# Preparation and recurrence of a hybrid decoder block: all gate rows loaded at once, the value convolution fed from an SBUF copy, and the recurrence's first tables and weights loaded inside the preparation

## The edit

The diff, cut to its core. The decay rows of all eight tiles are loaded by one burst into the memory that later holds the systems (`lt_all`), and the subtraction, the mask and the exponential work there in place. ScalarE copies each PSUM bank of a value block to `plain` (with three columns of the half before ahead of it); the convolution is then three VectorE operations over 512 columns from `plain`, and TensorE may write the bank again once the copies and the scaling are done. A new allocation `early` outlives `prepare`: it holds the tables of four chunks and ring slot 0. Its loads are issued inside `prepare`, at three places of the order. The solve starts 6 dense steps later and is spread over 88 instead of 92.

```diff
@@ the order of the side work
-SOLVE_WAIT, SOLVE_TICKS, MERGE_WAIT, CROSS_AT = 18, 92, 8, 12
+SOLVE_WAIT, SOLVE_TICKS, MERGE_WAIT, CROSS_AT, EARLY_V = 24, 88, 8, 12, 8
...
     side("solved")
+    side("early")
+    dense(4)
+    side("early_solved")
+    dense(len(UNITS) * KD - EARLY_V - emitted[0])
+    side("early_values")
     dense(1 << 20)
@@ prepare: memory
+plain = ph.sb("plain", [P, 2, W_EXTRA - 1 + HALF])
-    q_dec = ph.sb("q_dec", [P, PAIRS, QW])
-    g_rows, decay = ph.sb("g_rows", [P, 2, HEADS, CHUNK]), ph.sb("decay", [P, 2, HEADS, CHUNK])
+    q_dec = g.early[:, 5].rearrange("p (b n) -> p b n", b=PAIRS)
+    decay = lt_all[:, 0:TILES * HEADS * CHUNK].rearrange("p (t h i) -> p t h i", t=TILES, h=HEADS)
@@ prepare: SyncE
         def load_rows(t):
-            if t >= 2:
-                sp.wait_ge(less_done, t - 1)
             for c, half in enumerate(halves):
                 src = d["gcum"][c].rearrange("(h t) i -> t h i", h=HEADS)[t]
-                sp.dma_start(g_rows[half, t % 2], ...).then_inc(ld_g[t % 2], 16)
+                sp.dma_start(decay[half, t], ...).then_inc(ld_g[t], 16)
...
             elif kind == "key" and index[0] == 0:
...
-                for t in range(2):
+                for t in range(TILES):
                     load_rows(t)
-            elif kind == "diff" and index[0] + 2 < TILES:
-                load_rows(index[0] + 2)
...
             elif kind == "solve_start":
...
+                sp.wait_ge(tile_done, TILES)
                 sp.dma_start(lt_all[:, 0:CHUNK * CHUNK], d["systems"]...).then_inc(ld_s, 16)
+            elif kind == "early":
+                sp.wait_ge(st_q, 16)
+                load_chunk(sp, g, d, 0)
+                for n in range(T_SLOTS):
+                    load_keys(sp, g, d, n, g.ld_early)
+            elif kind == "early_solved":
+                sp.wait_ge(st_s, 16)
+                for n in range(T_SLOTS):
+                    load_inv(sp, g, d, n, g.ld_early)
+            elif kind == "early_values":
+                for s in range(RING):
+                    sp.wait_ge(st_r[s], stored(s, len(ring_no)))
+                for n in range(T_SLOTS):
+                    load_values(sp, g, d, n, g.ld_early)
@@ prepare: ScalarE, a value block
+                act.activation(plain[:, half, 3:3 + HALF], ps[half][:], ACT.Copy).then_inc(scaled, 1)
+                if half:
+                    act.activation(plain[:, half, 0:3], tail[:, h, 0:3], ACT.Copy).then_inc(scaled, 1)
+                else:
+                    act.activation(tail[:, h, 0:3], ps[half][:, HALF - 3:HALF], ACT.Copy).then_inc(scaled, 1)
                 act.activation(stage[:, half], ps[half][:], ACT.Copy, scale=taps[:, h, 3:4]).then_inc(scaled, 1)
-                if half == 0:
-                    act.activation(tail[:, h, 0:3], ps[half][:, HALF - 3:HALF], ACT.Copy).then_inc(scaled, 1)
@@ prepare: GpSimd
             if t == 0:
                 pool.wait_ge(v_step, 11)
-            elif t >= 2:
-                pool.wait_ge(tile_done, t - 1)
-            pool.wait_ge(ld_g[t % 2], 32 * (t // 2 + 1))
+            pool.wait_ge(ld_g[t], 32)
@@ prepare: VectorE, the convolution of a unit
             for back in (1, 2, 3):
-                pieces = [(stage[:, half, back:HALF], ps[half][:, 0:HALF - back])]
-                if half:
-                    pieces.append((stage[:, half, 0:back], tail[:, h, 3 - back:3]))
...
-                for dst, src in pieces:
-                    dve.scalar_tensor_tensor(dst, src, tap, dst, ALU.mult, ALU.add).then_inc(conv, 1)
+                dve.scalar_tensor_tensor(stage[:, half], plain[:, half, 3 - back:3 - back + HALF], taps[:, h, 3 - back:4 - back],
+                                         stage[:, half], ALU.mult, ALU.add).then_inc(conv, 1)
@@ prepare: TensorE, first step of a dense unit
-                if m >= 2:
+                if m >= 2 and is_value(n - 1):
+                    pe.wait_ge(scaled, convolutions(m - 2))
+                elif m >= 2:
                     pe.wait_ge(out_done, m - 1)
@@ recur
+def slot_of(g, c):
+    s = c % RING_T
+    return g.ring[:, s - 1] if s else g.early[:, 5]
...
-        for n in range(T_SLOTS):
-            load_t(n)
-            for c in range(FIRST_W + 2 * n, FIRST_W + 2 * n + 2):
-                load_chunk(sp, g, d, c)
+        for c in range(1, FIRST_W + 2 * T_SLOTS):
+            load_chunk(sp, g, d, c)
...
     @block.scalar
-        for c in range(FIRST_W):
-            load_chunk(act, g, d, c)
@@ recur: TensorE, "w" of chunk n
-                pe.wait_ge(ld_t[s], 16 * 6 * (n // T_SLOTS + 1))
+                if n == 0:
+                    pe.wait_ge(g.ld_early, 16 * 6 * T_SLOTS)
+                if n >= T_SLOTS:
+                    pe.wait_ge(ld_t[s], 16 * 6 * (n // T_SLOTS))
@@ stick and build
-    k_all, v_raw = g.sbk, ph.sb("v_raw", [P, PAIRS, S])
+    k_all, v_raw = g.sbk, g.early[:, 0:PAIRS]
...
+        early = Scope(nc, "early", side="right")
+        g.early, g.ld_early, g.ring_ld = early.sb("rows", [P, 6, S]), early.sem("ld"), early.sems("ring_ld", RING_T)
         prepare(nc, g, d)
```

More of the change, by code:

```diff
@@ L531, in prepare @@
     taps, tail = ph.sb("taps", [P, HEADS, W_EXTRA]), ph.sb("tail", [P, HEADS, W_EXTRA])
-    stage = ph.sb("stage", [P, 2, HALF])
+    stage, plain = ph.sb("stage", [P, 2, HALF]), ph.sb("plain", [P, 2, W_EXTRA - 1 + HALF])
     ps = [ph.ps(f"s{i}", [P, HALF]) for i in range(2)]
@@ L535, in prepare @@
     hi_done, lo_done, mm_done, out_done = (ph.sem(n) for n in ("hi_done", "lo_done", "mm_done", "out_done"))
-    scaled, conv = ph.sem("scaled"), ph.sem("conv")
+    scaled, conv, edge_zero = ph.sem("scaled"), ph.sem("conv"), ph.sem("edge_zero")
     row = {name: ph.sb("row_" + name, [P, CHUNK]) for name in
-           ("a", "b", "mag", "e", "u", "lnu", "resid", "rec", "gl", "gcum", "beta")}
+           ("a", "b", "mag", "e", "u", "lnu", "resid", "gl", "gcum", "beta")}
     neg_a = ph.sb("neg_a", [P, 1])
@@ L548, in prepare @@
     q_std = ph.sb("q_std", [P, N_WANTED * PAIRS])
-    beta_sys, rn_sys, by_sys = (ph.sb(n, [P, CHUNK]) for n in ("beta_sys", "rn_sys", "by_sys"))
+    beta_sys, rn_sys = (ph.sb(n, [P, CHUNK]) for n in ("beta_sys", "rn_sys"))
+    by_sys = beta_sys
     rn_rows = ph.sb("rn_rows", [TH, P])
@@ L556, in prepare @@
     ring = ph.sb("ring", [P, RING, S])
-    q_sq = ph.sb("q_sq", [P, PAIRS, QW])
-    q_dec = ph.sb("q_dec", [P, PAIRS, QW])
-    g_rows, decay = ph.sb("g_rows", [P, 2, HEADS, CHUNK]), ph.sb("decay", [P, 2, HEADS, CHUNK])
+    q_dec = g.early[:, 5].rearrange("p (b n) -> p b n", b=PAIRS)
     lt_all, r_all = ph.sb("lt", [P, SOLVE_ROW]), ph.sb("r", [P, SOLVE_ROW])
-    part = ph.sb("part", [P, 2 * (SUB // 2) ** 2])
     def whole(table):
@@ L573, in prepare @@
     first_t, second_t, cross_t = (spare[:, k] for k in range(3))
-    half_way = spare[:, 3]
+    half_way, part = spare[:, 3], spare[:, 3].rearrange("p x s -> p (x s)")
+    q_sq = spare[:, 0].rearrange("p x s -> p (x s)").rearrange("p (b n) -> p b n", b=PAIRS)
     side_ps = ph.ps("side", [P, 3, S])
@@ L583, in prepare @@
         ph.sem(n) for n in ("ld_d", "ld_eg", "st_g", "a_step", "v_step", "tok_done", "total_done"))
-    ld_g, st_r = ph.sems("ld_g", 2), ph.sems("st_r", RING)
+    ld_g, st_r = ph.sems("ld_g", TILES), ph.sems("st_r", RING)
     qsq_done, qss_done, qstd_done, n_step, kt_done, keys_done = (
@@ L618, in convolutions @@
     def convolutions(m):
-        return 9 * (value_unit(m) // 2) + (9 if m % 2 else 3)
+        return 3 * (value_unit(m) + 1)
     @block.sync
@@ L660, in load_rows @@
         def load_rows(t):
-            if t >= 2:
-                sp.wait_ge(less_done, t - 1)
             for c, half in enumerate(halves):
                 src = d["gcum"][c].rearrange("(h t) i -> t h i", h=HEADS)[t]
-                sp.dma_start(g_rows[half, t % 2], src.unsqueeze(0).to_broadcast([CHUNK, HEADS, CHUNK])).then_inc(ld_g[t % 2], 16)
+                sp.dma_start(decay[half, t], src.unsqueeze(0).to_broadcast([CHUNK, HEADS, CHUNK])).then_inc(ld_g[t], 16)
         ab = d["proj"][0][0:2 * HEADS].rearrange("r n -> (r n)").rearrange("(k x c i) -> k c x i", k=2, c=2, i=CHUNK)
@@ L715, in _ @@
                 sp.dma_start(d["solved"].rearrange("s j i -> s (j i)"), r_all[:, 0:CHUNK * CHUNK]).then_inc(st_s, 16)
+            elif kind == "early_solved":
[7 more added lines that the diff above has]
+                    load_values(sp, g, d, n, g.ld_early)
         store_unit(len(UNITS) - 1)
-        sp.wait_ge(st_q, 16)
-        sp.wait_ge(st_s, 16)
         for s in range(RING):
@@ L807, in _ @@
                 act.wait_ge(masked, t + 1)
-                act.activation(decay[:, t % 2], decay[:, t % 2], ACT.Exp).then_inc(exp_done, 1)
+                act.activation(decay[:, t], decay[:, t], ACT.Exp).then_inc(exp_done, 1)
             elif kind == "value":
@@ L853, in spread @@
                 pool.wait_ge(v_step, 11)
-            elif t >= 2:
-                pool.wait_ge(tile_done, t - 1)
```

(77 more changed lines are left out.)

## The program it belongs to

```python
h = modulate(rmsnorm(x, norm1_w), shift1, scale1)
sb_qkv, dn_qkv, dn_z, dn_b, dn_a, br_gates = jnp.split(h @ w_in, IN_SPLITS, axis=-1)
o_a = stick_breaking_attention(...)                    # 8 heads of 64
dn_qkv = silu(causal_dwconv(dn_qkv, dn_conv_w))        # width 4, over positions
g, beta = -exp(A_log) * softplus(dn_a + dt_bias), sigmoid(dn_b)
# gated delta rule: 8 heads, keys 64, values 128, 16 chunks of 64 positions
gcum = cumsum(g)                                       # within a chunk
decay = exp(gcum[i] - gcum[j])                         # where j <= i, else 0
L = strict_lower((beta * k) @ k.T * decay)
T = inverse(I + L)                                     # 64 x 64, 8 heads x 16 chunks = 128 of them
u, w = T @ (v * beta), T @ (beta * k * exp(gcum))
intra = (q @ k.T) * decay
for each chunk, in order:
    v_new = u - w @ state
    o     = (q * exp(gcum)) @ state + intra @ v_new
    state = state * exp(g_last) + (k * exp(g_last - gcum)).T @ v_new
# then gated RMSNorm, the merge of both branches, output projection, conv SwiGLU MLP, final RMSNorm
```

## Where the time went without the edit

| | |
|---|---|
| median of 3 runs | 842.15 us (830.16 to 850.73) |
| the profiled execution, its own time | 831.58 us |
| its span on the slowest core | 830.2 us (cores: 806.6 to 830.2) |
| TensorE (PE) busy | 691.2 us, 83% |
| VectorE (DVE) busy | 381.2 us, 46% |
| ScalarE (ACT) busy | 227.6 us, 27% |
| GpSimd (POOL) busy | 115.2 us, 14% |
| HBM traffic | 172 GB/s over the span |
| dense steps of `prepare` (L1042) | first at 162.7 us, last at 429.1 us |

### Its profile

The page is one execution under the profiler, slowest core; times in us unless marked ns, Lnnn a source line. Parts: engine busy times, 40 slices in busy tenths (PEclk is TensorE's granted clock), DMA queues, the critical chain, the costliest instruction groups (busy, mean ns, idle before and its releaser), DMA issues. The chain is left out here.

```text
span 830.2 us, 13479 instructions; the slowest of 8 cores (806.6 to 830.2 us)
## 1 busy us (share of the span) xinstructions
PE 691.2 (83%) x5551; PEld 588.6 (71%) x5551; DVE 381.2 (46%) x615; ACT 227.6 (27%) x426; POOL 115.2 (14%) x81
## 2 busy tenths in 40 slices
PE   0619898899775859998966879998899996999994
PEld 0417688877554747787855769997357996999994
DVE  4899587113213399993300213333646255444201
ACT  5243334432022124443310001134334002233101
POOL 0020223223044231121100000000333000000000
PEclk9859998699887979998987989999769996999998
DMA  8993883036646602233229999993900779888600
GB/s 268 315 295 110 245 201 104 27 96 156 168 101 166 215 25 75 79 102 112 81 89 214 263 234 226 204 331 135 388 1 2 228 229 334 303 289 277 201 2 26
DMA packets 95583, 143.51 MB, mean 173 GB/s; under 512 B 50913, under 2 KB 62497, under 8 KB 95266
## 3 DMA queue, kind: packets, MB, share of 16 engines
q1 hardware_dynamic: 95234, 141.60, 57.0%
q10 hardware_dynamic: 288, 1.05, 0.4%
HBM read 123.68 MB, written 18.94 MB: 172 GB/s over the span
## 5 line engine op out<-in xcount | busy, mean ns | idle before, releaser
L1042 PE MATMUL prep_ps_s<-h_hi,h_w_hi 128*128 128x512 f32 x256 | 111.2, 434 | 16.4 <-ACT prep_stage L754 11.5
L1042 PE MATMUL prep_ps_s<-h_hi,h_w_lo 128*128 128x512 f32 x256 | 105.9, 414 | 2.4 <-issue 2.4
L1042 PE MATMUL prep_ps_s<-h_lo,h_w_hi 128*128 128x512 f32 x256 | 106.6, 417 | 0.0
L1861 PE MATMUL tail_ps_b<-tail_h,weights_ring 128*128 128x130 f32 x704 | 83.9, 283 | 2.8 <-DVE tail_h L1817 2.8
L1861 PEld LDWEIGHTS tail_ps_b<-tail_h,weights_ring 128*128 128x128 f32 x704 | 82.7, 197 | 4.0 <-issue 3.0
L1042 PEld LDWEIGHTS prep_ps_s<-h_hi,h_w_hi 128*128 128x128 f32 x256 | 51.7, 202 | 33.8 <-issue 13.4
L1387 PE MATMUL recur_ps_own<-h_own,weights_ring 128*128 128x130 f32 x448 | 63.8, 295 | 9.1 <-DMA weights_ring<-w_tail_dram 9.0
L1387 PEld LDWEIGHTS recur_ps_own<-h_own,weights_ring 128*128 128x128 f32 x448 | 56.7, 202 | 13.9 <-DMA weights_ring<-w_tail_dram 9.6
L1042 PEld LDWEIGHTS prep_ps_s<-h_hi,h_w_lo 128*128 128x128 f32 x256 | 51.5, 201 | 12.9
L1042 PEld LDWEIGHTS prep_ps_s<-h_lo,h_w_hi 128*128 128x128 f32 x256 | 51.7, 202 | 10.6
L838 POOL TENSOR_TENSOR h_w_lo<-h_raw,h_w_hi 128x1024 fp32r<-128x1024 f32 x15 | 38.4, 2562 | 133.9 <-ACT h_w_hi L731 116.8
(11 more groups left out here) (243 smaller groups left out, 1055.9 us busy)
## 6 DMA issues: line engine op xcount, KB each, us to landing
weights_ring<-w_tail_dram SPq DMA_DIRECT2D x106, 512.0 KB, 9.0
pa_wa<-w_ada_dram SPq DMA_DIRECT2D x40, 512.0 KB, 12.0
h_raw<-w_in_dram SPq DMA_DIRECT2D x25, 514.0 KB, 5.5
proj_dram<-prep_stage SPq DMA_DIRECT2D x16, 256.0 KB, 4.4
keys_dram<-prep_ring SPq DMA_DIRECT2D x8, 512.0 KB, 7.1
value_dram<-prep_ring SPq DMA_DIRECT2D x8, 512.0 KB, 3.8
recur_keys<-keys_dram SPq DMA_DIRECT2D x32, 128.0 KB, 5.5
recur_value<-value_dram SPq DMA_DIRECT2D x32, 128.0 KB, 6.3
```

The lines of the kernel that those rows point to most:

```text
L1042: mm = pe.matmul(ps[half][:], w, h, start=q == 0 and i == 0, stop=q == KD - 1 and i == 2)
L1861: mm = pe.matmul(out_of(i, rhs.shape[-1]), g.ring[:, c % RING_T, j * P:(j + 1) * P], rhs[:, n], start=n == 0, stop=n == total - 1)
```

## Timing with the edit

Run time went down by 3.2%.

| | before | after |
|---|---|---|
| median of 4 runs each | 836.15 us (827.76 to 850.73) | 803.62 us (800.65 to 826.62) |
| ratio | | 0.9682, 95% interval 0.9623 to 0.9742 |
| profiled execution, its own time | 831.58 us | 803.33 us |
| span of the slowest core | 830.2 us | 802.0 us |
| PE / DVE / ACT / POOL busy | 691.2 / 381.2 / 227.6 / 115.2 us | 681.0 / 379.7 / 235.6 / 119.1 us |

The kernel is faster by 26.6 us (3.18% of 836.15 us). It moves the same bytes in the same number of packets. A ratio is always to the kernel before that ran in the same group, and it leaves out executions that a lower clock on the cores of one die made longer, which the medians and spans of times include; so the gain is 26.6 us and not the 32.5 us between the two medians.

A forecast was written before the change was run, and what follows sets the result against it. TensorE was taken to set the pace from the dense steps on. Gate rows 8, convolution 6 and recurrence 9, less 3 for delayed loads and stores, gave 20 us off about 837 us: 817 us, range 802 to 834.

The forecast's parts named there:

- the side that was given 0.62: Whole kernel: faster by over 2%, chance 0.62; within 2% had 0.33, slower by over 2% had 0.05.
- The waits at the start of the recurrence (21.4 us) give back 9 us: Recurrence start: tables are there at once and about 3 MB less passes full queues; 9 of 21.4 us of waits gained.
- The second weight chunk's load stays: Recurrence: the second weight chunk's load and the phase's closing stay, within the 9 us counted of 21.4 us.
- The late value loads delay the end of the preparation, a part of the 3 us: Late value loads share the queues with the last store; with the burst delaying key stores, a loss of 3 us.
- One burst removes most of the waiting for gate rows, 8 us: Before the systems' products: one burst removes most of GpSimd's 46.6 us load wait behind TensorE's 15.5 us; gain 8 us.
- The convolution and the later solve give 6 us, as a bank is free after ScalarE's copies: Dense unit's 9.2 of 11.5 us wait: bank free after ScalarE's copies, with the solve's later start; gain 6 us.
- The strongest way to the other side, loads bound by bytes while the burst holds up the keys, 837 us: Recurrence and gate rows bound by bytes and packets, burst holds up keys: gain shrinks to 5 us, 837 us, within 2%.

## Review

### Why the prediction held, and where it was off

The change made the kernel 26.6 us faster (ratio 0.9682, interval 0.9623 to 0.9742). **The main causes are the early loading and the gate rows' burst: with nothing loaded early the kernel is 11.4 us slower than the changed one, and with the gate rows loaded in pairs again it is 9.4 us slower.** Each interval is about 4 us to either side, so the two can't be ranked. The convolution and the later solve together are worth about 3 us, with an interval that includes none. These are 24 of the 27 us; the rest lies within the intervals.

The forecast was 817 us, a gain of 20 us from a base of 837 us, with 802 to 834 us as the range. Measured were 803.62 us, inside but only 1.6 us above the lower end, and on the side that was given 0.62. The gain was 6.6 us larger than forecast, and the ratio puts the base that goes with 803.62 us at 830 us instead of 837. Its sum was 8 + 6 + 9 - 3. That the total came so near is in part luck: two terms were too small and one was too large.

- *The waits at the start of the recurrence (21.4 us) give back 9 us.* Right in mechanism, too small. The stretch from the last dense step to the first weight product went from 7.4 to 3.7 us, and that from there to the last product with the state from 119.7 to 110.5 us. That is 12.9 us in the two traces, and undone alone the early loading cost 11.4 us. The term matches the idle time that went (3.7 us and 4.5 us). It left out the work that the waits slow down: before, the granted clock was 0.83 from 450 to 490 us, after it was 1.00 from 450 us on.
- *The second weight chunk's load stays.* Right: it is the one wait for a load that is left there, 6.1 us.
- *The late value loads delay the end of the preparation, a part of the 3 us.* Wrong. The stretch behind the last dense step became shorter with them, 3.7 us, since TensorE's first weight chunk was there; with nothing loaded early it was 7.3 us.
- *One burst removes most of the waiting for gate rows, 8 us.* The size holds (6.3 us between the traces from the last key transpose to the last system product, 9.4 us of the kernel when undone alone), the mechanism only half. GpSimd's wait for rows went, from 46.6 to 2.4 us, but most of TensorE's was not removed, it was gathered: 15.5 us of waits before the systems and 4.8 us in the keys became one wait of 21.4 us on the slowest core, because the burst's 16 loads held SyncE for 22.2 us ahead of the keys' stores. The forecast named this delay but put it inside 3 us. About half of what the stretch gained is idle time (2.4 us less) and the other half is the clock (2.1 us less busy time for the same products). Many short gaps kept the granted clock down while TensorE worked, 10.4 us of work at the low level in this stretch; one long gap put the low level where nothing ran, and 5.6 us of work were left there. With six tiles' rows loaded behind the keys' stores TensorE had slightly less idle time in the stretch than with the burst (14.9 against 15.6 us), but 11.7 us of work at the low clock and 40.9 instead of 37.5 us of busy time, and the kernel's ratio was 0.9755. The Trainium skill says on its page "TensorE: Matmul & The Clock Gate", in "Part 1: The HAM clock gate", that "the default state is throttled, and activity releases the throttle"; the trace agrees, with 0.50 (1.2 of 2.4 GHz) from 209 to 219 us, where TensorE did nothing, and 1.00 from 239 us on, where it was always busy.
- *The convolution and the later solve give 6 us, as a bank is free after ScalarE's copies.* This term was too large: put back together they cost 2.9 us, with an interval that includes none. The mechanism holds only in part. The bank is free earlier, but the forecast itself said that TensorE's transposes need the activated result a few steps later, and it gave that no price. In the trace they now wait 7.1 us for it, which they did not do before; with the 1.4 us left at the dense units that is 8.5 us against 11.5 us. With the convolution reading PSUM again and only the later solve kept, the kernel was 1.4 us slower, within the noise, and the single wait of 9.2 us did not return. With both put back it did, and the stage from the last system product to the last dense step became 2.8 us longer. Between the two traces this stage differs by 5.5 us. Of that, 1.9 us came back when only the gate rows were loaded in pairs again, so a part may belong to the burst; the rest is open. The copy also has a price. ScalarE got 8.0 us more work, which the forecast expected it to bear, but VectorE saved nothing: its three operations from SBUF take 2.33 us, or 4.3 us while GpSimd splits the weights, and it spent 51.5 us on the convolution, against 35.8 us from PSUM and 13.7 us on the short pieces before.
- *The strongest way to the other side, loads bound by bytes while the burst holds up the keys, 837 us.* The keys were held up, with the wait of 21.4 us, but the gain did not shrink. The bytes and packets are the same, and the recurrence still became 9.2 us shorter, because loads moved to where the queues had room: over the last 80 us of the preparation before, from 350 to 430 us, the DMA share was 0.26, and in the kernel after it was 0.45 from 350 to 425 us.

### What to carry to other kernels

When a wait of TensorE is weighed, look at the granted clock around it: its price is its length plus what the work at the low clock after it loses. In these traces 4.8 to 6.3 us more of such work went with 2.1 to 3.4 us more busy time for the same products. So waits at a phase's start can be worth more than they show, and one long gap can cost less than several short ones of the same sum. When an operand is moved to free a buffer, look for the next reader of the same result, as the wait may only move to it. A burst of loads with short rows is not free for what stands behind it in the same issuing engine's order; read that engine's own timeline before moving loads up. And when two edits remove the same wait, undo them both together before crediting either.

### What the runs showed of the hardware

**VectorE stands behind GpSimd when it reads two operands from SBUF.** In the kernel after, on core 2, VectorE's three convolution operations, and then GpSimd beside them (each line: start, length, engine, line, operation):

```profile
292.98 4.34 DVE L935 SCALAR_TENSOR_TENSOR prep_stage<-prep_plain,prep_taps,prep_stage 128x512 f32<-128x512 f32 x3
300.57 2.33 DVE L935 SCALAR_TENSOR_TENSOR prep_stage<-prep_plain,prep_taps,prep_stage 128x512 f32<-128x512 f32 x3
```

```profile
292.73 2.47 POOL L858 TENSOR_TENSOR h_w_lo<-h_raw,h_w_hi 128x1024 fp32r<-128x1024 f32 x1 [4.96 <-ACT h_w_hi L748]
```

The three that met GpSimd's 2.47 us took 4.34 us, the three that did not took 2.33 us. In the kernel before, core 1, GpSimd ran such a split from 317.03 to 319.42 us:

```profile
317.02 0.75 DVE L920 SCALAR_TENSOR_TENSOR prep_stage<-prep_ps_s,prep_taps,prep_stage 128x510 f32<-128x510 f32 x1
317.68 1.76 DVE L920 SCALAR_TENSOR_TENSOR prep_stage<-prep_tail,prep_taps,prep_stage 128x2 f32<-128x2 f32 x1
319.48 0.75 DVE L920 SCALAR_TENSOR_TENSOR prep_stage<-prep_ps_s,prep_taps,prep_stage 128x509 f32<-128x509 f32 x1
320.14 0.21 DVE L920 SCALAR_TENSOR_TENSOR prep_stage<-prep_tail,prep_taps,prep_stage 128x3 f32<-128x3 f32 x1
```

The operation with one operand in PSUM kept its 0.75 us; the tiny one with both in SBUF took 1.76 us, where the same form takes 0.21 us with GpSimd idle, and ended with GpSimd's. The Trainium skill states this on its page "SBUF — State Buffer", in "Who interferes with whom": with two SBUF inputs against a GpSimd operation that reads SBUF, the second to issue waits until the first is done. The trace agrees, with those numbers.

**SyncE comes late into a phase.** At the start of the recurrence ScalarE issued its first DMA at 433.02 us and SyncE at 436.25 us before, and after, TensorE started at 423.82 us and SyncE's first issue came at 427.86 us. On all eight cores of each profiled run it was as far behind the other engines' first instruction: 3.2 us before, 3.6 us with nothing loaded early, and 4.0 us in the other six runs. The profile does not show what it does in that time. In this kernel the second weight chunk lost its place on ScalarE's queue, and TensorE's 6.1 us wait follows; putting it back there was not tried.
